# A hybrid recurrence and attention trunk: padded keys, an earlier exponential, and the own block's mask on VectorE

**Trace summary.** The page is one execution under the profiler, slowest core; times in us unless marked ns, Lnnn a source line. Parts: engine busy times, 40 slices in busy tenths (PEclk is TensorE's granted clock), DMA queues, the critical chain, the costliest instruction groups (busy, mean ns, idle before and its releaser), DMA issues.

```text
span 2747.4 us, 68094 instructions; the slowest of 8 cores (2726.5 to 2747.4 us)
## 1 busy us (share of the span) xinstructions
PE 2457.2 (89%) x20832; PEld 1400.9 (51%) x20832; DVE 1826.8 (66%) x4664; ACT 1317.0 (48%) x2279; POOL 1318.0 (48%) x1493
## 2 busy tenths in 40 slices
PE   2699999999999999999856999999999999999997
PEld 2355555555555555555433555555555555555553
DVE  1366766777676667767535777777777677777773
ACT  1245554554545455555323554555455455545552
POOL 2345545554454555455423554554554455455543
PEclk8799999999999999999878999999999999999998
DMA  9933223323322332332985323322332233233222
GB/s 159 150 65 80 59 62 80 72 51 77 76 60 61 80 76 54 71 80 64 142 142 109 78 52 71 80 62 59 80 73 62 62 80 61 60 80 80 54 59 58
DMA packets 346321, 211.59 MB, mean 77 GB/s; under 512 B 289904, under 2 KB 317040, under 8 KB 345968
## 3 DMA queue, kind: packets, MB, share of 16 engines
q1 hardware_dynamic: 314800, 172.65, 27.9%
q0 software_dynamic: 31168, 34.60, 9.0%
HBM read 140.08 MB, written 33.55 MB: 63 GB/s over the span
## 4 chain that ended last, share of the span: by engine, by line
PE 40%; issue 20%; DVE 14%; POOL 13%; ACT 7%; DMA 3%; DVEq 1%; POOLq 1%; ACTq 0%; SPq 0%
PE P L333 17%; PE P L324 13%; PE P L411 5%; POOL S L947 4%; DVE lf L705 3%; POOL rq L919 3%; POOL qqT L925 3%; DVE O_bf L763 2%; DVE tR L791 2%; ACT EK L550 2%; DVE O_bf L808 2%; PE pb L379 1%; DVE tR L792 1%; PE pb L378 1%; DMA Win<-w_in 1%
## 5 line engine op out<-in xcount | busy, mean ns | idle before, releaser
L333 PE MATMUL P<-Win,xT 128*128 128x512 bf16 (+1 forms) x4608 | 1025.2, 373 | 36.1 <-DMA Win<-w_in 31.1
L333 PEld LDWEIGHTS P<-Win,xT 128*128 128x128 bf16 x4608 | 430.4, 99 | 472.7 <-issue 65.9
L411 PE MATMUL P<-Wout,OT 128*128 128x512 bf16 x2048 | 492.1, 384 | 24.0 <-DMA Wout<-w_out 21.1
L324 PE MATMUL P<-xT,Win 128*128 128x128 bf16 x8192 | 499.1, 221 | 11.0 <-DMA Win<-w_in 9.3
L324 PEld LDWEIGHTS P<-xT,Win 128*128 128x128 bf16 x8192 | 475.1, 99 | 40.7 <-issue 25.7
L936 POOL TENSOR_TENSOR qa<-tR 128x256 bf16<-128x256 f32 x128 | 94.3, 737 | 541.0 <-DVE tR L789 540.9
L411 PEld LDWEIGHTS P<-Wout,OT 128*128 128x128 bf16 x2048 | 183.2, 98 | 240.9 <-issue 61.4
L947 POOL TENSOR_TENSOR S<-S,ab 128x512 f32<-128x512 f32 x120 | 124.5, 1038 | 324.1 <-ACT ab L560 324.1
L573 ACT ACTIVATE PTp<-pb 128x512 bf16<-128x512 f32 x240 | 142.1, 592 | 259.2 <-PE pb L379 259.2
L808 DVE SCALAR_TENSOR_TENSOR O_bf<-pms,rden,gate_a 128x64 bf16<-128x64 f32 x1024 | 220.2, 277 | 65.5 <-DVE rden L802 65.3
L954 POOL TENSOR_TENSOR xr<-xr,tY 128x1024 f32<-128x1024 f32 x64 | 150.7, 2354 | 198.8 <-DVE tY L815 198.8
(11 more groups left out here) (92 smaller groups left out, 3967.3 us busy)
## 6 DMA issues: line engine op xcount, KB each, us to landing
xt<-x SPq DMA_DIRECT2D x64, 512.0 KB, 3.8
xr<-x SPq DMA_DIRECT2D x64, 512.0 KB, 3.6
Win<-w_in POOLq DMA_DIRECT2D x24, 1024.0 KB, 21.6
x<-xr SPq DMA_DIRECT2D x32, 512.0 KB, 3.2
out<-xr SPq DMA_DIRECT2D x32, 512.0 KB, 3.0
Wout<-w_out POOLq DMA_DIRECT2D x2, 4096.0 KB, 32.2
cs<-c_cs SPq DMA_DIRECT2D x64, 32.0 KB, 3.7
OT<-O_bf SPq DMA_TRANSPOSE x128, 3.3
```

The lines of the kernel that those rows point to most:

```text
L324: ins = pe.matmul(bank[:, hh * 128:(hh + 1) * 128], lhsT=Win[:, c, c0 + hh * 128:c0 + (hh + 1) * 128], rhs=xT[:, c, :], start=(c == 0), st ...
L333: ins = pe.matmul(bank[:, 0:w], lhsT=xT[:, c, :], rhs=Win[:, c, c0:c0 + w], start=(c == 0), stop=(c == 7))
L411: ins = pe.matmul(bank, lhsT=OT[:, cc, :], rhs=Wout[:, cc, h * 512:(h + 1) * 512], start=(cc == 0), stop=(cc == 15))
```

**Starting point.**

- median of 3 runs: 2797.7 us (2747.0 to 3017.75)
- profiled execution: 2748.98 us, span 2747.4 us
- spans of the 8 cores: 2726.5 to 2747.4 us
- granted TensorE clock, mean of a core: 0.968 to 0.974
- PE busy: 2457.2 us (89%)
- PEld busy: 1400.9 us (51%)
- DVE busy: 1826.8 us (66%)
- ACT busy: 1317.0 us (48%)
- POOL busy: 1318.0 us (48%)

**Reference program.**

```python
def sliding_window_attention(q, k, v, sinks):
    ...
    s = jnp.einsum('bnqkgd,bnskd->bnkgqs', qb, kw).astype(jnp.float32) * ATT_SCALE
    ...
    band = (diff >= 0) & (diff < WINDOW)
    ...
    s = jnp.where(mask[None, :, None, None, :, :], s, NEG_INF)
    ...
    p = jax.nn.softmax(jnp.concatenate([s, sink], axis=-1), axis=-1)[..., :-1]
    o = jnp.einsum('bnkgqs,bnskd->bnqkgd', p.astype(v.dtype), vw)

def hybrid_layer(x, w_in, w_out, g_pre, g_post, lb, g_head, sinks):
    proj = jnp.einsum('bsd,de->bse', rms_norm(x, g_pre), w_in)
    q_h, f_h, i_h, z_h, q_a, k_a, v_a, z_a = jnp.split(proj, SPLIT_POINTS, axis=-1)
    o_h = hgrn2(q_h, f_h, i_h, lb)      # gated linear recurrence, 8 heads, 128x128 state
    o_h = rms_norm(o_h, g_head)... * jax.nn.silu(z_h)
    o_a = sliding_window_attention(rotary(q_a), rotary(k_a), v_a, sinks) * jax.nn.silu(z_a)
    y = jnp.concatenate([o_h, o_a], axis=-1) @ w_out
    return x + rms_norm(y, g_post)
```

**Patch.** The keys are written into a wider tile of zeros, so that each key head has a 128 by 128 block of its own with the other head's rows zero, and the score matmuls contract over all 128 rows. The own block's mask matmul goes; its mask, now of ones and zeros, is multiplied into the exponentials PTc by VectorE (mask_att), and the values wait for that. The exponential of the first unit's own block comes before exp_bk and exp_bq on ScalarE. The squares of the recurrence's outputs go into tY, and hn goes.

```diff
-        ka = sb("ka", [128, 128], BF16)
-        kT = [sb("kT%d" % i, [128, 128], BF16) for i in range(2)]
+        ka = sb("ka", [128, 384], BF16)
+        kT = [sb("kT%d" % i, [128, 2, 128], BF16) for i in range(2)]
...
-                        sp.dma_start_transpose(out=kT[n % 2][:], in_=ka[:]).then_inc(s_kT, 16)
+                        sp.dma_start_transpose(out=kT[n % 2][:], in_=ka[:, 0:256]).then_inc(s_kT, 16)
...
                 def att_prev(g, u):
...
-                        pe.matmul(pb[:], lhsT=kT[1 - g % 2][gg * 64:(gg + 1) * 64, :], rhs=qaT[gg * 64:(gg + 1) * 64, 4 * jh:4 * jh + 4, :],
+                        pe.matmul(pb[:], lhsT=kT[1 - g % 2][:, gg, :], rhs=qaT[:, 4 * jh:4 * jh + 4, :],
                                   start=False, stop=True).then_inc(s_scp, 1)
                 def att_cur(g, u):
...
-                    pe.matmul(pb[:], lhsT=ident[:], rhs=mcur[:], start=True, stop=False)
-                    pe.matmul(pb[:], lhsT=kT[g % 2][gg * 64:(gg + 1) * 64, :], rhs=qaT[gg * 64:(gg + 1) * 64, 4 * jh:4 * jh + 4, :],
-                              start=False, stop=True).then_inc(s_scc, 1)
+                    pe.matmul(pb[:], lhsT=kT[g % 2][:, gg, :], rhs=qaT[:, 4 * jh:4 * jh + 4, :],
+                              start=True, stop=True).then_inc(s_scc, 1)
                 def att_values(g, u):
...
-                    pe.wait_ge(s_PTc, 4 * g + u + 1)
+                    pe.wait_ge(s_PTm, 4 * g + u + 1)
...
                 def square_o(g, h):
...
-                    act.activation(out=hn[:], in_=pO[:], func=AF.Square).then_inc(s_sqO, 1)
+                    after(act, s_yx, g - 1)
+                    act.activation(out=tY[:, 0:512], in_=pO[:], func=AF.Square).then_inc(s_sqO, 1)
...
                 def square_y(g):
...
+                    act.wait_ge(s_ssq, 2 * min(g + 2, G))
...
                         square_o(c, 0)
                         exp_prev(c, 0)
+                        exp_cur(c, 0)
                     if n is not None:
                         exp_bk(n, 0)
                         exp_bq(n, 0)
                     if c is not None:
-                        exp_cur(c, 0)
                         exp_prev(c, 1)
...
+                def mask_att(g, u):
+                    pt = PTc[u % 2][:].rearrange("p a t -> p (a t)")
+                    dve.wait_ge(s_PTc, 4 * g + u + 1)
+                    dve.tensor_tensor(out=pt, in0=pt, in1=mcur[:], op=ALU.mult).then_inc(s_PTm, 1)
...
                             decay_sum(c)
+                        mask_att(c, 0)
                         out_hgrn(c, 0)
...
                         out_att(c, 0)
+                        mask_att(c, 1)
                     if n is not None:
                         silu_q(n, 0)
...
                         silu_q(n, 1)
+                    if c is not None:
+                        mask_att(c, 2)
+                    if n is not None:
                         if n + 1 < G:
                             norm_x(n + 1)
                     if n is not None:
                         keys(n, 1)
                     if c is not None:
+                        mask_att(c, 3)
                         out_hgrn(c, 1)
                         out_att(c, 2)
...
+                pool.memset(ka[:], 0.0)
...
-                kav = ka[:].rearrange("p (a t c) -> p a t c", a=2, t=2)
+                kav = ka[:].rearrange("p (a r) -> p a r", a=2)[:, :, 0:64].rearrange("p a (t c) -> p a t c", t=2)
...
-        "c_mcur": np.tile(np.where(s <= t, 0.0, NEG), (1, 4)).astype(bf),
+        "c_mcur": np.tile(np.where(s <= t, 1.0, 0.0), (1, 4)).astype(bf),
```

More of the change, by code:

```diff
@@ L122, in build_program @@
         gpost = sb("gpost", [128, D], F32)
-        hn = sb("hn", [128, 512], F32)
         ident = sb("ident", [128, 128], BF16)
@@ L223, in build_program @@
         s_PTc = sem("PTc")
+        s_PTm = sem("PTm")
         s_pv = sem("pv")
@@ L754, in sum_o @@
                     after(dve, s_rqa, 2 * (g - 1) + h + 1)
-                    dve.tensor_reduce(out=ssq[:, h * 4:(h + 1) * 4], in_=heads(hn[:]), axis=AX.X, op=ALU.add).then_inc(s_ssq, 1)
+                    dve.tensor_reduce(out=ssq[:, h * 4:(h + 1) * 4], in_=heads(tY[:, 0:512]), axis=AX.X, op=ALU.add).then_inc(s_ssq, 1)
                 def out_hgrn(g, h):
```

**After the run.** Run time went up by 1.1%.

The change makes the kernel slightly slower: the ratio of its time to the time before is 1.0109, 95% interval 1.0095 to 1.0124. Its four runs lie between 2774.13 and 2779.84 us, and the profiled execution took 2774.13 us against 2748.98 us. Forecast were 2729 us, some 0.7% faster, and a range from 2650 to 2765 us. Executions in which the cores of one die run for a while at a lower clock than the others occur with every kernel here; where that costs over 1% they are left out of the ratios, and where a profiled execution was one, a core of the other die is read.

A forecast was written before the change was run, and what follows sets the result against it. The prediction took a loop through several engines, about 39.9 us a tile, as binding: 64 tiles times about 0.3 us, some 20 us from 2749 us, gives 2729 us, 8 in 10 between 2650 and 2765.

The forecast's parts named there:

- a loop through VectorE and GpSimd: Whole tile: about 39.9 us repeats through several engines, not TensorE alone; forecast about 0.3 us shorter in each of 64 tiles.
- TensorE's stop before the next scores goes away, and it sheds work: Before att_prev of the next unit: some 1.5 us stop removed; dropped mask matmuls save 1.2 us; TensorE gains roughly 3 us a tile.
- perhaps 0.1 us: At each remaining score matmul: full-height keys save perhaps 0.1 us more, given as an estimate.
- Little of TensorE's gain reaches the end: Last values wait for out_att of unit 2, behind out_hgrn and GpSimd's rq, so most of roughly 3 us is lost.
- 0.1 to 0.45 us a tile: At state_add: VectorE's 0.79 us wait for TensorE goes, the first mask multiply at 0.35 to 0.69 us takes its place.
- The other three multiplies fall mostly into idle time: On VectorE, after the first mask multiply: the other three fall mostly into its idle time; no separate size given.
- TensorE's other gain turns into a longer wait before the last values: Before the last unit's values, where TensorE stopped some 0.5 us: its remaining gain only lengthens this wait; no size given.
- how it might end slower: VectorE's queued multiplies each delay the loop 0.69 us and its wait for TensorE stays: about 2900 us; chance 0.07.

**Why the prediction was wrong.**

Forecast were 2729 us, from a loop through VectorE and GpSimd that gets about 0.3 us a tile shorter; measured were 2774.13 to 2779.84 us. The main cause of the slowdown is TensorE's clock. The change leaves TensorE idle for about 2.0 us once per tile, just before the values of the last attention unit, where it had waited about 0.5 us; in 36 of 56 steps the granted clock then falls from 1.00 to 0.50 for a few microseconds. In that time TensorE runs the gate projections, on which the next step waits: 8.72 us instead of 7.07 us. With eight idle matmuls put into that wait alone, all else unchanged, the clock stayed at 1.00 there in every step read, the projections took 7.07 us, and the kernel took 2713.43 to 2717.03 us in five executions of six; ratio 0.9902 to the kernel before, where the change has 1.0109. Five idle matmuls put into a shorter wait instead (1.1 us, ahead of the first unit's values, 18 us earlier) left it all as it was: 35 long steps of 56, ratio 1.0113.

Point by point, as the forecast had it:

- *TensorE's stop before the next scores goes away, and it sheds work: right.* That stop fell from 1.5 us a tile to nothing, and the mask and score matmuls of the block before follow at 0.22 and 0.21 us instead of 0.31 and 0.32 us. The forecast's "perhaps 0.1 us" for full-height keys was if anything small: the gap on either side of the score matmul shrank.
- *Little of TensorE's gain reaches the end, because the loop runs through VectorE and GpSimd: right, and its size in part by luck.* The forecast gave the loop 0.1 to 0.45 us a tile: the 0.79 us that VectorE waited for TensorE before it added to the recurrence's state (state_add), less one multiply at 0.35 to 0.69 us. A step without the fall of the clock went from 39.88 to 39.55 us, 0.33 us less. But with all four multiplies left out it went to 38.91 us: the rest of the change gave the loop 0.97 us, not 0.79, and the multiplies took 0.64 of it in two places, where the forecast had one.
- *The other three multiplies fall mostly into idle time: right for two, wrong for one.* The first, where the forecast put it, cost 0.32 us. The second runs beside GpSimd's first decay of the state, which is on the loop and took 1.32 us instead of 1.04, 0.28 us more. The last two left no mark on the step.
- *"TensorE's other gain turns into a longer wait before the last values": the mechanism is right, and this is the step that failed.* The wait was named and then counted as free. It was not, since the work right behind it ran in part at half clock in 36 of 56 steps, 1.70 us longer each time: 36 x 1.70 = 61 us lost, against 56 x 0.33 = 18 us won by the loop (three long steps of its own had cost the kernel before 7 us). The sum had no term for it.
- *The forecast of how it might end slower (each multiply delaying the loop by 0.69 us, about 2900 us) named the wrong cause.* The kernel without any multiply still had the wait, still lost its clock (0.942 to 0.954 in the mean) and came out level with the kernel before, ratio 1.0012.

The Trainium skill has the rule that was missed, in "TensorE: Matmul & The Clock Gate", section "What's actually happening": "the default state is throttled, and activity releases the throttle." The traces agree: 0.50 behind a 2.03 us wait in most steps, 1.00 behind the same wait cut to 0.30 us by idle matmuls. The kernel before, with granted clock 1.00 in nearly every steady step, had TensorE's idle time in two pieces, 1.5 us and 0.5 us, in different parts of the tile; the change left 2.0 us in one place. Why 1.5 us did no harm and 2.0 us did, no run here shows; nor which part of the change, the padded keys or the moved exponential, makes most of the wait.

**What to carry to other kernels.**

When a change takes work or waits from a TensorE that is already ahead of the loop, ask where its idle time will collect and which matmuls stand right behind it: if those are on the loop, count them at half clock in the price of the change. Look at the granted clock of short stretches behind the longest wait, before and after; a busy share that falls (89% to 87% here) with a mean clock that falls too (0.968 to 0.948 on the slowest cores) is its signature. Matmuls with no use, put into the wait, cost nothing while they fit into it and were worth about 60 us of 2774 here. And when work goes to an idle stretch of VectorE, look at what GpSimd does in that stretch: here that cost the loop nearly as much as the work that stood on it (0.28 and 0.32 us).

**What the runs showed of the hardware.**

- Behind a wait of 2.03 us, once in about 40 us with shorter waits of about 1.1 and 0.3 us besides, the granted clock halved, but not each time: behind two waits of the same 2.03 us, one step apart, it fell to 0.50 once and stayed at 1.00 once. Filling a 1.1 us wait 18 us earlier in the tile changed nothing (35 long steps of 56 against 36).
- The multiply of 512 bf16 elements by 512 bf16 elements in each partition, SBUF to SBUF, took 0.41 to 0.73 us in one tile, and GpSimd slowed beside it. In the trace of the change, one of the four multiplies beside GpSimd's decay of the state:

```profile
1230.64 1.32 POOL L960 TENSOR_TENSOR S<-S,ab 128x512 f32<-128x512 f32 x1 [5.00 <-ACT ab L560]
1230.65 0.41 DVE L799 TENSOR_TENSOR PTc<-PTc,mcur 128x512 bf16<-128x512 bf16 x1
...
1233.37 1.04 POOL L960 TENSOR_TENSOR S<-S,ab 128x512 f32<-128x512 f32 x1
...
1235.15 0.73 DVE L799 TENSOR_TENSOR PTc<-PTc,mcur 128x512 bf16<-128x512 bf16 x1
```

  The decay of the state that starts with a multiply took 1.32 us, the one with no multiply beside it 1.04 us; over the first layer that operation (L960) has a mean of 1172 ns with the multiplies and 1037 ns without them. The Trainium skill, "SBUF — State Buffer", section "🔬 SBUF: two separate sides", has VectorE operations with two SBUF inputs among those that exclude GpSimd from a shared port, and says that the one that comes second is blocked for the whole instruction of the first. That the two get in each other's way agrees, 1.32 against 1.04 us; a full block does not show, as only 0.28 us were lost beside a multiply of 0.41 us.
